# The feed-forward of a decoder layer by Strassen's seven products instead of eight, in fp32 on one Trainium2 core

**Trace summary.** The page is one execution under the profiler, slowest core; times in us unless marked ns, Lnnn a source line. Parts: engine busy times, 40 slices in busy tenths (PEclk is TensorE's granted clock), DMA queues, the critical chain, the costliest instruction groups (busy, mean ns, idle before and its releaser), DMA issues. The chain is left out here.

```text
span 3585.0 us, 52347 instructions
## 1 busy us (share of the span) xinstructions
PE 3292.1 (92%) x21605; PEld 2990.4 (83%) x21605; DVE 1807.0 (50%) x2885; ACT 1414.7 (39%) x2100; POOL 454.0 (13%) x442
## 2 busy tenths in 40 slices
PE   4899999999289999996679699999999999999998
PEld 3799999999278888886658589999999999999987
DVE  6232333221278888885467544454454454444465
ACT  6233422322155555552035433343343433433454
POOL 0000000000166666652200000000000000000000
PEclk6899999999699999997689899999999999999999
DMA  5132322321722332222056563344344343343353
GB/s 197 43 68 67 69 69 66 94 72 55 274 84 90 102 101 90 89 77 81 25 183 226 189 234 135 135 159 153 135 163 154 135 172 140 135 173 127 135 211 112
DMA packets 232384, 449.97 MB, mean 126 GB/s; under 512 B 41382, under 2 KB 115292, under 8 KB 228028
## 3 DMA queue, kind: packets, MB, share of 16 engines
q1 hardware_dynamic: 230020, 428.07, 35.5%
q10 hardware_dynamic: 2128, 18.56, 1.4%
HBM read 363.11 MB, written 83.47 MB: 125 GB/s over the span
## 5 line engine op out<-in xcount | busy, mean ns | idle before, releaser
L2796 PE MATMUL ff_p<-ff_h_hi,ff_w_hi 128*128 128x384 f32 (+1 forms) x1536 | 502.3, 327 | 23.9 <-DMA ff_h_lo<-tmp_h 23.9
L2798 PE MATMUL ff_p<-ff_h_hi,ff_w_lo 128*128 128x384 f32 (+1 forms) x1536 | 502.6, 327 | 0.0
L2797 PE MATMUL ff_p<-ff_h_lo,ff_w_hi 128*128 128x384 f32 (+1 forms) x1536 | 501.7, 327 | 0.0
L412 PE MATMUL pin_pz<-hi,pin_whi 128*128 128x424 f32 (+1 forms) x1320 | 469.5, 356 | 14.3 <-DVE pin_wlo L528 14.3
L413 PE MATMUL pin_pz<-lo,pin_whi 128*128 128x424 f32 (+1 forms) x1320 | 467.2, 354 | 0.0
L414 PE MATMUL pin_pz<-hi,pin_wlo 128*128 128x424 f32 (+1 forms) x1320 | 467.2, 354 | 0.0
L2815 PE MATMUL ff_p<-ff_w_lo,ff_f_hi 128*128 128x512 f32 (+1 forms) x1088 | 426.7, 392 | 0.0
L2816 PE MATMUL ff_p<-ff_w_hi,ff_f_lo 128*128 128x512 f32 (+1 forms) x1088 | 426.4, 392 | 0.0
L2814 PE MATMUL ff_p<-ff_w_hi,ff_f_hi 128*128 128x512 f32 (+1 forms) x1088 | 423.9, 390 | 0.0
L2899 DVE TENSOR_TENSOR ff_w_lo<-ff_w,ff_w_hi 128x1024 fp32r<-128x1024 f32 x192 | 235.2, 1225 | 345.0 <-ACT ff_w_hi L2847 345.0
L2847 ACT ACTIVATE ff_w_hi<-ff_w 128x1024 fp32r<-128x1024 f32 x192 | 203.6, 1060 | 388.8 <-PE ff_p L2816 384.5
(11 more groups left out here) (521 smaller groups left out, 5531.8 us busy)
## 6 DMA issues: line engine op xcount, KB each, us to landing
ff_w<-in_w_unit SPq DMA_DIRECT2D x192, 512.0 KB, 5.3
ff_w<-in_w_unit SPq DMA_DIRECT2D x48, 2048.0 KB, 8.0
tmp_z<-pin_z SPq DMA_DIRECT2D x32, 1024.0 KB, 5.2
mix_rb<-tmp_rows_p SPq DMA_DIRECT2D x16, 1152.0 KB, 6.2
pin_w<-in_w_in SPq DMA_DIRECT2D x33, 512.0 KB, 5.0
gat_wa<-in_w_ada ACTq DMA_DIRECT2D x8, 2048.0 KB, 28.5
mix_zb<-tmp_z SPq DMA_DIRECT2D x16, 640.0 KB, 4.3
tmp_h<-op_h_hi SPq DMA_DIRECT2D x17, 512.0 KB
```

Source lines behind the costliest of these rows:

```text
L412: pe.matmul(pz[:, g, 0:n], whi[:, u, k], hi[:, k, at:at + n], start=(k == 0), stop=False)
L2796: pe.matmul(dst, w1_hi[:, u, k], hi, start=(k == 0), stop=False)
L2797: pe.matmul(dst, w1_hi[:, u, k], lo, start=False, stop=False)
L2798: mm = pe.matmul(dst, w1_lo[:, u, k], hi, start=False, stop=(k == KT - 1))
```

**Old kernel.**

| | before |
|---|---|
| time, median of 3 runs | 3601.35 us (3584.58 to 3615.23) |
| profiled execution: its span | 3585.0 us (own time of that run: 3584.58 us) |
| PE busy | 3292.1 us, 92% |
| PEld (weight loads) busy | 2990.4 us, 83% |
| DVE (VectorE) busy | 1807.0 us, 50% |
| ACT (ScalarE) busy | 1414.7 us, 39% |
| POOL (GpSimd) busy | 454.0 us, 13% |
| bytes moved by DMA | 449.97 MB, mean 126 GB/s |
| chain that ended last | PE 42%, of it each feed-forward matmul line 7% |

**Computes.**

```python
D_MODEL = 1024
SEQ = 2048
DEC_BATCH = 8
DEC_SEQ = 8
D_FF = 4 * D_MODEL
...
        x = x + g1 * rmsnorm(y, norm_post_mix[l])
        h = rmsnorm(x, norm_pre_ffn[l]) * (1 + sc2) + sh2
        f = jnp.square(jax.nn.relu(h @ w_ff1[l])) @ w_ff2[l]
        x = x + g2 * rmsnorm(f, norm_post_ffn[l])
```

**Modification.** Both products of the feed-forward go by Strassen's scheme in Winograd's form: operands are cut into quarters, and seven products of half-size operands replace eight, with sums of quarters formed before and sums of products formed after.

- The 2112 tokens are taken in three groups of 704, each two halves of 352.
- A unit is a pair of 128-channel output blocks by one group. A group has 16 units for the first layer and 16 for the second (four for each of four blocks of 1024 hidden channels), which makes 96 units of 7 products. A product is 4 steps of 3 matmuls, each 352 columns wide.
- `xp` holds the four input quarters and their sums for a block of 1024 input channels, split into `x_hi` and `x_lo`, one buffer for each product; a new block comes 15 times in all. `w_hi` and `w_lo` hold one buffer for each product too.
- The sums of weights (four for each unit) are formed by VectorE in the first group, stored to HBM, and reloaded in the other two groups.
- ScalarE copies the first product out of PSUM, and VectorE adds the products up: seven additions of 128x352 for each unit, into one staging buffer `st`.
- The hidden layer is stored to HBM (`f`) by GpSimd's queue and loaded back as the input of the second layer. The second layer's output goes to HBM (`yo`) too: the first of its four blocks is written, and the other three are added by accumulating DMAs.
- The output is channels by tokens now, so TensorE transposes it tile by tile before the last norm. This is done amid the next group's units for eleven tiles, and behind the last unit for six (`TAIL`).
- The output projection stores `h` unsplit, as `hT`, and its `h_split` on both engines is gone. The prefetch buffers `wr` are released before the feed-forward.

Lines of the new code (removed lines are those of the functions above):

```diff
...
-                sp.dma_start(d["h"][t, 1], h_lo[:, u].bitcast(F32)).then_inc(h_out[u], 16)
+                n, u = ROWN[t], t % 2
+                sp.wait_ge(h_shift, t + 1)
+                sp.dma_start(d["hT"][:, :, t * P:t * P + n], ht[:, u, :, 0:n]).then_inc(h_out[u], 16)
 
...
+HALF_T = TOK // 6
+GRP_T = 2 * HALF_T
+TGROUPS = TOK // GRP_T
+KH = KT // 2
+CELL = KH * P
+QB = DFF // D
+FF1_UNITS = DFF // (2 * P)
+FF2_UNITS = QB * (D // (2 * P))
+GUNITS = FF1_UNITS + FF2_UNITS
+PRODUCTS = 7
+P1, P6, P5, P7, P2, P3, P4 = range(PRODUCTS)
+SPARE = PRODUCTS
+W11, W12, W21, W22, WS1, WS2, WS4 = range(7)
+WS3 = W21
+X11, X12, X21, X22, XT1, XT2, XT4 = range(7)
+XT3 = X12
+W_OF = (W11, WS2, WS1, WS3, W12, WS4, W22)
+X_OF = (X11, XT2, XT1, XT3, X21, X22, XT4)
+W_SUMS = (WS1, WS3, WS2, WS4)
...
+        UNITS = TGROUPS * GUNITS
+        BLOCKS = TGROUPS * (1 + QB)
+        xp = sb("xp", [P, 7, KH * HALF_T])
+        x_hi, x_lo = (sb(n, [P, PRODUCTS, KH * HALF_T], F32R) for n in ("x_hi", "x_lo"))
+        wp = sb("wp", [P, 2, 7, CELL])
+        w_hi, w_lo = (sb(n, [P, PRODUCTS, CELL], F32R) for n in ("w_hi", "w_lo"))
+        p1, p16, p167, p165 = (sb(n, [P, HALF_T]) for n in ("p1", "p16", "p167", "p165"))
+        st = sb("st", [P, 2, 2, HALF_T])
+        yt = sb("yt", [P, KT, P])
+        x = sb("x", [P, D])
+        tmp = sb("tmp", [P, D])
+        gate = sb("gate", [P, D])
+        stat = sb("stat", [P, 2, 3])
+        ps = ctx.enter_context(nc.psum_tensor("ff_ps", [P, PRODUCTS + 1, 512], F32))
...
+        group = lambda n: n // GUNITS
+        rank = lambda n: n % GUNITS
+        is_ff1 = lambda n: rank(n) < FF1_UNITS
+        is_fresh = lambda n: group(n) == 0
+        squares = lambda n: group(n) * FF1_UNITS + min(rank(n), FF1_UNITS)
+        block_of = lambda n: group(n) * (1 + QB) + (0 if is_ff1(n) else 1 + (rank(n) - FF1_UNITS) // QB)
+        opens_block = lambda n: n == 0 or block_of(n) != block_of(n - 1)
+        ends_block = lambda n: n + 1 < UNITS and block_of(n + 1) != block_of(n)
+        since = lambda n: n - min(m for m in range(n + 1) if block_of(m) == block_of(n))
+        loads_block = lambda n: block_of(n) + 1 < BLOCKS and since(n) == (8 if is_ff1(n) else 1)
+        subtracts_block = lambda n: block_of(n) + 1 < BLOCKS and since(n) == (10 if is_ff1(n) else 2)
+        w_landed = lambda n: 16 * sum(2 if is_fresh(m) else 4 for m in range(n % 2, n + 1, 2))
+        s_stored = lambda n: 32 * sum(1 for m in range(n % 2, n + 1, 2) if is_fresh(m))
+        cell = lambda a, i: a[:, i].rearrange("p (k c) -> p k c", k=KH)
+        xcell = lambda a, i: a[:, i].rearrange("p (k c) -> p k c", k=KH)
+        tokens = lambda g: slice(g * GRP_T, (g + 1) * GRP_T)
...
+            def load_w(n):
+                u, r = n % 2, rank(n)
+                if n >= 2:
+                    sp.wait_ge(wlo_ready, PRODUCTS * (n - 1))
+                    sp.wait_ge(s_out[u], s_stored(n - 2))
+                if is_ff1(n):
+                    chunk = lambda i: d["w_unit"][1 + 2 * (r // 4), 2 * (r % 4) + i]
+                else:
+                    chunk = lambda i: d["w_unit"][2 + 2 * ((r - FF1_UNITS) // QB), 2 * ((r - FF1_UNITS) % QB) + i]
+                sp.dma_start(wp[:, u, W11:W12 + 1].rearrange("p a c -> p (a c)"), chunk(0)).then_inc(w_in[u], 16)
+                if is_fresh(n):
+                    sp.dma_start(wp[:, u, W21:W22 + 1].rearrange("p a c -> p (a c)"), chunk(1)).then_inc(w_in[u], 16)
+                    return
+                sp.dma_start(wp[:, u, W22], chunk(1)[:, CELL:2 * CELL]).then_inc(w_in[u], 16)
+                sp.dma_start(wp[:, u, WS3], d["w_sums"][r, :, 0]).then_inc(w_in[u], 16)
+                sp.dma_start(wp[:, u, WS1:WS4 + 1], d["w_sums"][r, :, 1:4]).then_inc(w_in[u], 16)
+
+            def store_sums(n):
+                u, r = n % 2, rank(n)
+                sp.wait_ge(sums, 4 * (n + 1))
+                sp.dma_start(d["w_sums"][r, :, 0], wp[:, u, WS3]).then_inc(s_out[u], 16)
+                sp.dma_start(d["w_sums"][r, :, 1:4], wp[:, u, WS1:WS4 + 1]).then_inc(s_out[u], 16)
 
             def load_x(b):
+                g, k = divmod(b, 1 + QB)
                 if b:
...
+            def load_tile(t, n):
+                rows = ROWN[t]
+                if t:
+                    sp.wait_ge(turned, 2 * t)
+                    sp.wait_ge(y_sum, t)
+                    sp.wait_ge(y_out, 16 * t)
+                sp.wait_ge(st_out, 16 * GUNITS * group(n))
+                sp.dma_start(yt[:, :, 0:rows], d["yo"][:, :, t * P:t * P + rows]).then_inc(yt_in, 16)
+                sp.dma_start(x[0:rows, :], d["x1"][t * P:t * P + rows, :]).then_inc(res_in, 16)
+
+            def store_tile(t):
+                rows = ROWN[t]
+                sp.wait_ge(x_done, t + 1)
+                sp.dma_start(d["y"][t * P:t * P + rows, :], x[0:rows, :]).then_inc(y_out, 16)
+
+            load_w(0)
             load_x(0)
...
+            for n in range(UNITS):
+                if n + 1 < UNITS and is_fresh(n + 1):
+                    store_sums(n + 1)
+                if n - 2 in finished:
+                    store_tile(finished[n - 2])
+                if n + 2 < UNITS:
+                    load_w(n + 2)
+                if loads_block(n):
+                    load_x(block_of(n) + 1)
+                if n + 1 in finished:
+                    load_tile(finished[n + 1], n)
+            sp.wait_ge(xlo_ready, PRODUCTS * BLOCKS)
+            for i, t in enumerate(TAIL):
+                sp.dma_start(x_t(i)[0:ROWN[t]], d["x1"][t * P:t * P + ROWN[t], :]).then_inc(S(f"res{i}"), 16)
...
+        @block.gpsimd
+        def _(pool):
+            for n in range(UNITS):
+                g, r = group(n), rank(n)
+                if is_ff1(n):
+                    pool.wait_ge(squared, 4 * squares(n + 1))
+                    at = 2 * (r % 4)
+                    pool.dma_start(d["f"][r // 4, :, at:at + 2, tokens(g)], st[:].rearrange("p r h c -> p r (h c)")
+                                   ).then_inc(st_out, 16)
+                    continue
+                for part in (c22_ready, c11_ready, c12_ready, c21_ready):
+                    pool.wait_ge(part, n + 1)
+                k, o = divmod(r - FF1_UNITS, QB)
+                to, src = d["yo"][:, 2 * o:2 * o + 2, tokens(g)], st[:].rearrange("p r h c -> p r (h c)")
+                if k:
+                    pool.dma_start(to, src, accum_op=ALU.add).then_inc(st_out, 16)
+                else:
+                    pool.dma_start(to, src).then_inc(st_out, 16)
 
         @block.tensor
...
+            def turn(dst, src, rows):
+                for k in range(KT // 2):
+                    mm = pe.transpose(dst[0:rows, k * P:(k + 1) * P], src[:, k, 0:rows], keep["ident"][:])
+                mm.then_inc(turned, 1)
+
+            for n in range(UNITS):
+                for i, read in enumerate((p1_ready, p16_ready, c22_ready, p167_ready, c11_ready, c12_ready, c21_ready)):
+                    if n:
+                        pe.wait_ge(read, n)
+                    pe.wait_ge(wlo_ready, PRODUCTS * n + i + 1)
+                    if opens_block(n):
+                        pe.wait_ge(xlo_ready, PRODUCTS * block_of(n) + i + 1)
+                    dst = ps[:, i, 0:HALF_T]
+                    for k in range(KH):
+                        wh, wl = cell(w_hi, i)[:, k], cell(w_lo, i)[:, k]
+                        xh, xl = xcell(x_hi, i)[:, k], xcell(x_lo, i)[:, k]
+                        pe.matmul(dst, wh, xh, start=(k == 0), stop=False)
+                        pe.matmul(dst, wh, xl, start=False, stop=False)
+                        mm = pe.matmul(dst, wl, xh, start=False, stop=(k == KH - 1))
+                    mm.then_inc(prod, 1)
+                    if n in finished and i in (1, 3):
+                        t, half = finished[n], i // 2
+                        if half == 0:
+                            pe.wait_ge(yt_in, 16 * (t + 1))
+                        if t or half:
+                            pe.wait_ge(half_read, 2 * t + half)
+                        turn(ps[:, SPARE], yt[:, KH * half:KH * half + KH], ROWN[t])
+            for i, t in enumerate(TAIL):
+                pe.wait_ge(S(f"yt{i}"), 16)
+                if i == 0:
+                    pe.wait_ge(half_read, 2 * t)
...
+            def relu(n, q):
+                act.wait_ge((c22_ready, c11_ready, c12_ready, c21_ready)[q], n + 1)
+                act.activation(quarters_st[q], quarters_st[q], ACT.Relu).then_inc(relued, 1)
+
+            def square(n, q):
+                act.wait_ge(relued, 4 * squares(n) + q + 1)
+                act.activation(quarters_st[q], quarters_st[q], ACT.Square).then_inc(squared, 1)
+
+            def split_w(n, i):
+                act.wait_ge(w_in[n % 2], w_landed(n))
+                if is_fresh(n):
+                    act.wait_ge(sums, 4 * (n + 1))
+                if n:
+                    act.wait_ge(prod, PRODUCTS * (n - 1) + i + 1)
```

(152 more changed lines are left out.)

310 lines of the change are left out of this document (67 added, 243 removed).

**Effect.** Change in run time: +4.3%.

| | before | after |
|---|---|---|
| time, median of 4 runs | 3604.34 us | 3754.03 us (3749.03 to 3774.59) |
| ratio to before | | 1.0433 (95%: 1.0392 to 1.0473) |
| profiled execution: its span (own time) | 3585.0 us (3584.58 us) | 3752.9 us (3754.63 us) |

The account below looks back on a forecast made before the run. The prediction took the feed-forward to be bound by TensorE. From 3601 us it took 182 saved and added 111 (32 VectorE, 40 uneven load and bursts, 15 start, 24 end), about 3530; it predicted 3535 us, range 3455 to 3680.

Parts of the forecast that it names:

- The matmul rate: TensorE's feed-forward matmuls: 0.16 us for 352 columns, from the line through 0.227 us at 512 and 0.175 at 384.
- The saving: Feed-forward on TensorE: 1,498 us of work replaced by 1,290, about 26 returned by transposes and waits, 182 us off.
- the sum that put nothing on the staging buffer: Whole-kernel total: 3601 - 182 + 111, about 3530 us, with no added term for `st`.
- uneven load and DMA bursts: Feed-forward: 40 us lost, as the second layer moves 3.5 to 4.2 MB a unit, near 300 GB/s.
- the strongest case on the other side: Second-layer units: accumulating store from `st` takes 15 us, not under 9; 19 us a unit; slower overall had chance 0.22.
- The rival's time, 3780 us: Whole kernel if each of 48 second-layer units lasts 19 us: about 3780 us; slower overall had chance 0.22.
- the rest of the sum: Feed-forward, first to last matmul: 1,290 us of matmuls, plus about 26, some 32 and 40 us.
- 98 for transposes, VectorE and bursts: Feed-forward additions: about 26 us transposes and waits, some 32 first-group VectorE work, 40 uneven load and DMA bursts.
- VectorE's 62 us a block of four units in the first group: Second-layer blocks, first group: weight sums raise VectorE's work from 51 to 62 us against 54; some 32 us lost.
- The head: Feed-forward's start: waits for loads, differences and sums, 15 us more.
- The end: After the last unit: six tiles to reload, transpose and normalise where a dozen microseconds sufficed, 24 us more.

**Why the prediction was wrong.**

The prediction was 3535 us, 1.9% faster; measured were 3754 us, 4.3% slower. The main cause: the four quarter results of a unit share one staging buffer, which is stored to HBM as a whole and may not be written again until that store has landed. So a unit lasts the transfer plus the work from the first quarter's write to the next store's start. In the first layer these are 8.0 to 8.7 and 8.0 to 8.6 us, in the second 9.7 to 10.5 and 5.3 to 7.6 us (means by group of tokens). That makes 16 to 18 us, and the 13.4 us of matmuls no longer count. With each quarter stored and released by itself, same work and bytes, the kernel took 3515 us instead of 3754, 2% faster than before the change; with the same four small transfers but one joint release it took 3793 us.

Point by point:

- The matmul rate was right. 0.16 us a matmul of 352 columns was read off a line through 512 and 384 columns, and 0.16 us was measured, 13.4 us for a unit of 84. The saving was there: with quarters released singly the first layer ran at 13.7 to 14.2 us a unit.
- The step that failed is the sum that put nothing on the staging buffer. It charged 40 us for "uneven load and DMA bursts" and named the store only as the strongest case on the other side: an accumulating transfer of 15 us "instead of under 9", for second-layer units alone. The mechanism was the right one and 15 us was too long: about 11 were measured. But the bound was wrong too. The first layer's plain store takes part in the same ring, and after its landing come not only VectorE's additions but its splits, the weight sums and ScalarE's ReLU and squaring. Those units ran at 16.8 to 17.2 us and had been forecast at 13.4, without a rival. Of the gain from opening the ring, about 140 us lie in the first layer's 48 units and 80 in the second's.
- The rival's time, 3780 us, came near the measured one partly by luck: it puts the whole loss into the second layer by a transfer too long, and nothing into the first.
- With the ring open the rest of the sum holds well. It gives 1290 us of matmuls and 98 for transposes, VectorE and bursts, 1388 us from the first matmul to the last; with quarters released singly 1406 us were measured. How these 98 us divide was not confirmed.
- The accumulation mattered less than the ring. Replaced by plain writes, it gave back 92 us, and moving 8 KB instead of 704 KB 119 us, each still slower than before the change.
- VectorE's 62 us a block of four units in the first group, against 54 of matmuls, was not the main limit: with the same work on VectorE, but quarters released singly, the kernel was 239 us faster. Its work does count where it lies inside the ring. With the sums of weights formed anew in every group, and none stored or reloaded, the kernel took 3733 us: the ring's work grew by 1.9 us a unit in the first layer of the last two groups, and its transfer shrank by 1.4 to 1.7 us with the lighter traffic.
- The head was charged 15 us and cost 9.1. The end was charged 24 us and cost 29.6: the last accumulating store alone took 6.8 us on quiet DMA engines, the reload 4.4, and one tile followed another on VectorE after 3.3 us, six in all.
- The clock fell with TensorE's idle time: granted at 1.00 in the feed-forward before, it averages 0.94 after and 0.97 with quarters released singly. A matmul step is 0.29 us where it is 0.50 (1.2 GHz). The prediction had no term for it. The slow steps cost TensorE at most about 80 us after the change and 29 us with quarters released singly; how much of that fell beside other work was not measured.

The Trainium skill, page "DMA: Bandwidth & Descriptors", section "Anatomy of one DMA — SWDGE (gpsimd) path", gives 2.0 us plus bytes at 436 GB/s for one transfer issued from GpSimd. For 704 KB that would be 3.7 us, an estimate by that page, and with the 8.0 to 8.6 us of work measured here the first layer's ring would have closed in about 12 us, inside the matmuls' 13.4. The runs disagree with it as a forecast under load: 8.5 us for the plain store beside the other traffic, 11.2 accumulating, and 6.5 us for an accumulating one of 8 KB.

**What to carry to other kernels.**

Price a single staging buffer as a ring, not as a load: transfer from issue to landing in the traffic of that stage, plus everything the engines do in order between the first write after the landing and the next issue; if that exceeds the work of TensorE for the same unit, the ring is the rate, however idle each engine is. Release and store the buffer in the pieces in which it is written: that costs no memory, and here it turned a loss of 4.3% into a gain of 2.0%. Loads that come once in a few units should be spread over them (17 us more, 2.6% in all). Before moving work to an idle engine, look for the loads that wait for its result: moved to GpSimd, the weight sums closed a second ring, load, sums, store of the sums, next load, of 15.8 to 16.8 us a unit. And before a small gain is read from whole times, take out the stages that were not touched: here they differed by up to 23 us between executions.

**What the runs showed of the hardware that was not expected.**

- An accumulating transfer of 704 KB to HBM had a median of 11.2 us from issue to landing beside the loads, a plain one 7.6 us in its place, and an accumulating one of 8 KB 6.5 us. Alone, at the end, the accumulating 704 KB took 6.8 us.
- In the first 16 units the plain store of 704 KB took 8.0 us on average while the weight sums were stored beside it (1 MB a unit), and 5.8 us where they were not.
- Four transfers of 176 KB had medians of 4.4 to 4.6 us when started apart, and 7.0 to 8.0 us when started together.
- GpSimd needed 1.45 to 1.59 us for a 128x512 fp32 addition or subtraction (1.4 to 1.8 us over all runs), VectorE 0.69 us.
- After 2.73 us of idle time TensorE's granted clock was 0.50 (1.2 GHz) for about 6 us, and matmuls of 352 columns started 0.29 us apart instead of 0.16.
